# A ConvFFN that streams the sample's rows without spacer columns, four halo tokens, and a scaling moved by one product

**Profile.** How to read it: one execution, slowest core, us unless ns; L and a number is a source line. 1 busy time by engine, 2 the same in 40 slices (tenths; PEclk the granted TensorE clock), 3 DMA queues, 4 the chain that set the end, 5 groups by cost and what they waited for, 6 DMA issues and landing times.

```text
span 1785.4 us, 32635 instructions; the slowest of 8 cores (1776.0 to 1785.4 us)
## 1 busy us (share of the span) xinstructions
PE 1591.5 (89%) x11572; PEld 1008.8 (57%) x11572; DVE 1121.0 (63%) x2227; ACT 991.0 (56%) x1792; POOL 702.6 (39%) x951
## 2 busy tenths in 40 slices
PE   1378999859999999999996899987799999999998
PEld 1246666545555555555553566654566665656665
DVE  0236566648983698468922566674699369847972
ACT  1357677555673467247722767755466446726750
POOL 2145656533440344025412566654154134403430
PEclk9779999979999999999998999998899999999999
DMA  9993342254755475538396122106296669647836
GB/s 161 203 227 66 71 71 43 20 82 83 131 101 92 66 131 103 92 53 139 66 165 109 24 42 44 25 2 94 42 153 107 105 115 154 109 82 140 143 70 130
DMA packets 66381, 172.23 MB, mean 96 GB/s; under 512 B 12960, under 2 KB 31904, under 8 KB 65712
## 3 DMA queue, kind: packets, MB, share of 16 engines
q0 software_dynamic: 48224, 142.86, 49.4%
q1 hardware_dynamic: 18000, 27.29, 5.6%
HBM read 301.47 MB, written 11.49 MB: 175 GB/s over the span
## 4 chain that ended last, share of the span: by engine, by line
PE 80%; DVE 6%; DMA 5%; ACT 4%; issue 3%; another core or an unknown queue 1%; POOL 1%; DVEq 0%; ACTq 0%; SPq 0%; POOLq 0%
PE ps_ring L456 27%; PE ps_qkv L456 19%; PE ps_pv L697 17%; PE ps_scores L456 12%; DMA sb_XT<-xT 2%; ACT sb_OV L802 1%; DMA sb_OV<-w_ffn_out 1%; DMA sb_OV<-w_ada 1%; DMA sb_OV<-w_ffn_in 1%; PE ps_pv L609 1%; PE ps_pv L456 1%; DVE sb_OV L1016 1%; PE ps_scores L592 1%; DVE sb_OV L1097 1%
## 5 line engine op out<-in xcount | busy, mean ns | idle before, releaser
L456 PE MATMUL ps_ring<-sb_OV 128*128 128x256 bf16 (+5 forms) x3624 | 540.5, 307 | 46.1 <-DVE sb_XT L1061 17.1
L1291 POOL TENSOR_TENSOR sb_OV<-sb_OV 128x368 bf16<-128x368 f32 (+2 forms) x264 | 260.3, 987 | 543.8 <-ACT sb_OV L909 543.0
L456 PEld LDWEIGHTS ps_ring<-sb_OV 128*128 128x128 bf16 x3624 | 349.9, 101 | 214.6 <-issue 69.0
L456 PE MATMUL ps_qkv<-sb_OV 128*128 128x370 bf16 (+4 forms) x2016 | 356.4, 331 | 12.6 <-DMA sb_OV<-w_in 7.0
L697 PE MATMUL ps_pv<-sb_OV 128*128 128x368 bf16 (+2 forms) x2112 | 347.9, 327 | 15.8 <-DMA sb_OV<-w_ffn_out 8.1
L697 PEld LDWEIGHTS ps_pv<-sb_OV 128*128 128x128 bf16 x2112 | 208.0, 99 | 153.0 <-issue 23.7
L456 PEld LDWEIGHTS ps_qkv<-sb_OV 128*128 128x128 bf16 x2016 | 198.0, 99 | 152.9 <-issue 28.9
L456 PE MATMUL ps_scores<-sb_OV 128*128 128x370 bf16 (+2 forms) x1408 | 241.5, 324 | 0.0
L456 PEld LDWEIGHTS ps_scores<-sb_OV 128*128 128x128 bf16 x1408 | 137.4, 98 | 89.9 <-issue 0.2
L904 ACT ACTIVATE sb_OV<-ps_scores,sb_small 128x368 f32<-128x368 f32 (+2 forms) x176 | 117.1, 666 | 110.0 <-PE ps_scores L456 110.0
L904 ACT ACTIVATE sb_OV<-ps_ring,sb_small 128x368 f32<-128x368 f32 (+2 forms) x176 | 117.0, 666 | 103.0 <-PE ps_ring L456 103.0
(11 more groups left out here) (131 smaller groups left out, 1685.1 us busy)
## 6 DMA issues: line engine op xcount, KB each, us to landing
sb_OV<-w_ffn_in POOLq DMA_DIRECT2D x132, 512.0 KB, 6.6
sb_OV<-w_ffn_out POOLq DMA_DIRECT2D x48, 704.0 KB, 9.9
sb_OV<-w_ada POOLq DMA_DIRECT2D x48, 512.0 KB, 7.5
sb_XT<-xT SPq DMA_DIRECT2D x10, 1024.0 KB, 27.7
yT<-sb_XT SPq DMA_DIRECT2D x2, 2944.0 KB, 19.6
sb_OV<-w_in POOLq DMA_DIRECT2D x4, 1024.0 KB, 29.1
sb_OV<-w_out POOLq DMA_DIRECT2D x2, 2048.0 KB, 36.8
sb_OV<-w_in POOLq DMA_DIRECT2D x2, 1536.0 KB, 45.2
```

The lines of the kernel that those rows point to most:

```text
L456: ins = e.matmul(out, a, b, start=i == 0, stop=i == len(pairs) - 1)
L1291: e.tensor_tensor(actT[:, f, o:o + B.OW], conv[0][i][:, 0:B.OW], conv[1][i][:, 0:B.OW], ALU.mult)._wait_ge(*ACT_SILU.at((A.n, v))).then_in ...
```

**Starting point.**

| | before |
|---|---|
| time, median of 3 | 1785.29 us (1783.18 to 1787.13) |
| profiled execution, span of the slowest core | 1785.4 us (cores 1776.0 to 1785.4) |
| granted TensorE clock, both dies | 0.959 |
| busy: PE, weight loads | 1591.5 us (89%), 1008.8 us |
| busy: VectorE, ScalarE, GpSimd | 1121.0 us (63%), 991.0 us (56%), 702.6 us (39%) |
| chain that ended last | PE 80%, DVE 6%, DMA 5%, ACT 4% |
| matmuls (PE instructions) | 11572 |

**Computes.**

```python
def _layer(x, c, pos, attend, conv_prev, p):
    ...
    u = jax.nn.gelu(zu)
    ...
    s_out = _spatial_gate(u, vg, p['w_s'], p['b_s'])
    x = x + g_a * (jnp.concatenate([a_out, s_out], axis=-1) @ p['w_out'])
    h = _rmsnorm(x, p['g_ffn']) * (1 + sc_f) + sh_f
    hu = h @ p['w_ffn_in']                       # 1024 -> 2 x 2816
    ext = jnp.concatenate([conv_prev.astype(hu.dtype), hu], axis=1)
    conv = p['conv_b'] + sum(p['conv_w'][j] * ext[:, j:j + t] for j in range(CONV_W))   # CONV_W = 3
    gate, up = jnp.split(conv, 2, axis=-1)
    x = x + g_f * ((jax.nn.silu(gate) * up) @ p['w_ffn_out'])
    return x, k, v, vg, ext[:, -(CONV_W - 1):]
```

**Patch.** The sample's rows lie in the FFN's input and in the activations as 16 x 8 columns without empty ones. In the last sub-pass each up group of 8 matmuls becomes two groups into the same bank, one of W + 2 prompt columns and one of 128 sample columns, written with a stride into 16 x 10 slots; the down product streams W + 128 columns. The convolution still sweeps 160 columns. The passes' widths are split anew (for layer 0 from 390, 390, 390, 389, 389, 229 prompt columns to 387 five times and 242; for layer 1 from 368 five times and 208 to 366, 366, 365, 365, 365, 221). The halo tile passes 4 of its 128 tokens through u, the output projection and the add to x. VectorE scales the two pieces of the next pass behind products 2 and 4, not 1 and 3.

```diff
--- before.py
+++ after.py
@@ -74,7 +74,7 @@
         self.full = [B for B in self.blks if not B.kv_only]
         self.t0 = cols[0] * 128
         self.W = 128 * len(cols)
-        self.lo = 128 if self.blks[0].kv_only else 0
+        self.lo = 252 if self.blks[0].kv_only else 0
         self.samp = cols[-1] == 19
         self.pw = self.W - 128 if self.samp else self.W
         self.par = idx % 2
@@ -193,8 +193,8 @@
 
     def __init__(self, s, t0, W, samp, c0):
         self.s, self.t0, self.W, self.samp, self.c0 = s, t0, W, samp, c0
-        self.OW = W + (160 if samp else 0)
-        self.N = self.OW + 2
+        self.CW = W + (160 if samp else 0)
+        self.N = self.CW + 2
         self.XW = W + (128 if samp else 0)
 
 
@@ -222,9 +222,9 @@
 
 def ffn_passes(l):
     t0 = 255 if l == 0 else 384
-    total = NPT - t0 + 160
+    total = NPT - t0 + 144
     widths = [total // 6 + (1 if i < total % 6 else 0) for i in range(6)]
-    widths[5] -= 160
+    widths[5] -= 144
     out = []
     for p in range(3):
         out.append(Pass(l, p, t0, widths[2 * p:2 * p + 2], p == 2))
@@ -358,13 +358,14 @@
         cb = Carver()
         NWG, NWD, NCV = 5, 3, 3
         WG = [cb.take([8, 256], BF16) for _ in range(NWG)]
-        hF = cb.take([8, 784], BF16)
+        hF = cb.take([8, 792], BF16)
         hsave = cb.take([8, 2], BF16)
         assert cb.off <= at_tmp
         cb.off = at_tmp
-        tmpF = [cb.take([2, 392], F32) for _ in range(2)]
-        rstdF = cb.take([392], F32)
-        conv = [[cb.take([390], F32) for _ in range(NCV)] for _ in range(2)]
+        tmpF = [cb.take([2, 390], F32) for _ in range(2)]
+        rstdF = cb.take([390], F32)
+        conv = [[cb.take([408], F32) for _ in range(NCV)] for _ in range(2)]
+        assert cb.off <= at_wout
         assert cb.off <= at_wout
         cb.off = at_wout
         actT = cb.take([NF, 780], BF16)
@@ -678,8 +679,13 @@
 
                                 if A.turn(v) >= 3:
                                     e.wait_ge(*DVE_CONV.at((*A.before(v), half, 0)))
-                                group(up_bank(A, v, half)[:, 0:B.N], [(WG[n % NWG][:, k, half * 128:half * 128 + 128], hF[:, k, B.c0:B.c0 + B.N]) for k in range(8)]).then_inc(
-                                    *PE_UP.up((A.n, v, half)))
+                                ps, c1 = up_bank(A, v, half), B.c0 + B.W + 2
+                                wk = [WG[n % NWG][:, k, half * 128:half * 128 + 128] for k in range(8)]
+                                ins = group(ps[:, 0:B.W + 2], [(wk[k], hF[:, k, B.c0:c1]) for k in range(8)])
+                                if B.samp:
+                                    rows = ps[:, B.W + 2:B.W + 162].rearrange("p (s t) -> p s t", t=10)[:, :, 2:10]
+                                    ins = group(rows, [(wk[k], by_seq(hF[:, k, c1:c1 + 128])) for k in range(8)])
+                                ins.then_inc(*PE_UP.up((A.n, v, half)))
                     for m in range(8):
                         n = (3 * l + A.p) * 8 + m
                         e.wait_ge(*WD_IN[n % NWD].at(n))
@@ -694,7 +700,7 @@
                             for f in range(NF):
                                 if m == 0 and f in (0, NF - 2, NF - 1):
                                     e.wait_ge(*POOL_ACT.at((A.n, 2 * (NF - 3 if f == 0 else f) + B.s)))
-                                ins = e.matmul(PS[4 + u % 2][:, 0:B.OW], WD[n % NWD][:, f, :], actT[:, f, o:o + B.OW], start=f == 0, stop=f == NF - 1)
+                                ins = e.matmul(PS[4 + u % 2][:, 0:B.XW], WD[n % NWD][:, f, :], actT[:, f, o:o + B.XW], start=f == 0, stop=f == NF - 1)
                             ins.then_inc(*PE_DOWN.up((A.n, u)))
                         if not A.last and m in (1, 2):
                             if m == 1:
@@ -870,7 +876,8 @@
                         B, T = X, X.T
                         if T.idx >= 2:
                             e.wait_ge(*PE_WO.at((T.n - 2, 3)))
-                        e.activation(mixT[T.par][:, 0:4, B.b * 128:B.b * 128 + 128], heads(PVb[:, 0:512], 4, 128), AF.Copy)._wait_ge(*PE_TO.at(B.n)).then_inc(*ACT_MIX.up(B.n))
+                        c0, c1 = max(T.lo, B.b * 128), B.b * 128 + 128
+                        e.activation(mixT[T.par][:, 0:4, c0:c1], heads(PVb[:, 0:512], 4, 128)[:, :, 128 - (c1 - c0):128], AF.Copy)._wait_ge(*PE_TO.at(B.n)).then_inc(*ACT_MIX.up(B.n))
                     elif kind == "fq":
                         squares_ffn(passes[l][0], arg)
                     elif kind == "fn":
@@ -901,11 +908,11 @@
                                     e.activation(rows[:, :, 0:2], ccS[:, j, :].rearrange("p (s r) -> p s r", r=2), AF.Copy).then_inc(*ACT_CC.up((l, v, half, "in")))
                                     e.activation(cvs[:, j, :].rearrange("p (s r) -> p s r", r=2), ps[:, B.W:B.W + 170].rearrange("p (s t) -> p s t", t=10)[:, :, 0:2],
                                                  AF.Copy)._wait_ge(*ACT_CC.at((l, v, half, "in"))).then_inc(*ACT_CC.up((l, v, half)))
-                                e.activation(conv[half][A.turn(v) % NCV][:, 0:B.OW], ps[:, 2:B.N], AF.Identity, bias=conv_bT[:, l, j:j + 1], scale=conv_wT[:, l, 2, j:j + 1]).then_inc(
+                                e.activation(conv[half][A.turn(v) % NCV][:, 0:B.CW], ps[:, 2:B.N], AF.Identity, bias=conv_bT[:, l, j:j + 1], scale=conv_wT[:, l, 2, j:j + 1]).then_inc(
                                     *ACT_CONV.up((A.n, v, half)))
                         if v >= 1:
                             w = v - 1
-                            cg = conv[0][A.turn(w) % NCV][:, 0:A.subs[w % 2].OW]
+                            cg = conv[0][A.turn(w) % NCV][:, 0:A.subs[w % 2].CW]
                             e.activation(cg, cg, AF.Silu)._wait_ge(*DVE_CONV.at((A.n, w, 0, 0))).then_inc(*ACT_SILU.up((A.n, w)))
                     if not A.last:
                         nxt = passes[l][A.p + 1]
@@ -1046,7 +1053,8 @@
                         if T.idx >= 2:
                             e.wait_ge(*PE_WO.at((T.n - 2, 3)))
                         e.wait_ge(*ACT_U.at((T.n, 1)))
-                        e.tensor_tensor(mixT[T.par][:, 4:8, B.b * 128:B.b * 128 + 128], heads(PS[5], 4, 128), uT[T.par][:, :, B.b * 128:B.b * 128 + 128],
+                        c0, c1 = max(T.lo, B.b * 128), B.b * 128 + 128
+                        e.tensor_tensor(mixT[T.par][:, 4:8, c0:c1], heads(PS[5], 4, 128)[:, :, 128 - (c1 - c0):128], uT[T.par][:, :, c0:c1],
                                         ALU.mult)._wait_ge(*PE_Z.at(B.n)).then_inc(*DVE_GATE.up(B.n))
                     elif kind == "xadd":
                         T, N = X, X.W - X.lo
@@ -1100,13 +1108,10 @@
 
                         for i in range(2):
                             k, ts = 2 * j + i, by_seq(t[:, i, pw:w])
-                            rows = hF[:, k, c + pw:c + pw + 160].rearrange("p (s t) -> p s t", t=10)[:, :, 2:10]
+                            rows = by_seq(hF[:, k, c + pw:c + w])
                             e.tensor_tensor(ts, ts, mod_col(l, 32 + k, True), ALU.mult)._wait_ge(*DVE_NORM.at((A.n, q, j))).then_inc(*DVE_NORM.up((A.n, "s", j, i)))
                             ins = e.tensor_tensor(rows, ts, mod_col(l, 24 + k, True), ALU.add)._wait_ge(*DVE_NORM.at((A.n, "s", j, i)))
                         ins.then_inc(*DVE_NORM.up((A.n, "s", j)))
-                if w > pw:
-                    gaps = hF[:, :, c + pw:c + pw + 160].rearrange("p k (s t) -> p k s t", t=10)[:, :, :, 0:2]
-                    e.memset(gaps, 0.0).then_inc(*DVE_NORM.up((A.n, "gaps")))
 
             def front(A):
 
@@ -1121,7 +1126,7 @@
                     e.tensor_scalar(hF[:, :, c0:c0 + 2], hF[:, :, c0:c0 + 2], mcore[:, 0:1], None, ALU.mult).then_inc(*DVE_HALO.up((A.n, "front")))
                 c = A.W0 + A.W1
                 if A.last:
-                    e.wait_ge(*DVE_NORM.at((A.n, "gaps")))
+                    e.wait_ge(*DVE_NORM.at((A.n, "s", 3)))
                 e.tensor_copy(hsave[:, :, :], hF[:, :, c:c + 2])._wait_ge(*DVE_HALO.at((A.n, "front"))).then_inc(*DVE_HALO.up((A.n, "save"), 1))
                 e.wait_ge(*DVE_HALO.at((A.n, "save")))
                 e.tensor_copy(den[:, 0, 0:2], hsave[:, 0, :]).then_inc(*DVE_HALO.up((A.n, "h")))
@@ -1139,8 +1144,7 @@
                             e.scalar_tensor_tensor(xs, yb[:, 0:B.W], MOD[l][:, 40 + m, 0:1], xs, ALU.mult, ALU.add)._wait_ge(*PE_DOWN.at((A.n, u))).then_inc(*DVE_FX.up((A.n, u, "p")))
                             if m > 0:
                                 e.wait_ge(*DVE_FX.at((A.n, u - 2)))
-                            rows = yb[:, B.W + 2:B.W + 162].rearrange("p (s t) -> p s t", t=10)[:, :, 0:8]
-                            e.tensor_tensor(by_seq(tmpy), rows, mod_col(l, 40 + m, True), ALU.mult).then_inc(*DVE_FX.up((A.n, u, "g")))
+                            e.tensor_tensor(by_seq(tmpy), by_seq(yb[:, B.W:B.W + 128]), mod_col(l, 40 + m, True), ALU.mult).then_inc(*DVE_FX.up((A.n, u, "g")))
```

(13 more changed lines are left out.)

**Forecast.** TensorE was taken to set the end in both layers' FFNs. From 1785.3 us, 11 net for removed columns came off, 2.5 went back on, 1.5 for the halo came off: 1775.3, stated as 1776 us, range 1770 to 1782.

**Outcome.** Change in run time: +0.64%.

The changed kernel takes 1796.5 us (median of the four undisturbed executions, 1794.02 to 1800.38) against 1785.03 us before; the ratio is 1.0064, 95% interval 1.0045 to 1.0082. It is slower by about 11 us, outside the range of 1770 to 1782. (Executions in which the cores of one die ran disturbed at a lower clock are left out here and in every ratio.)

The account below looks back on a forecast made before the run.

Parts of the forecast that it names:

- the cost of the split: FFN up products: 704 sample matmuls of 128 columns, near 56 ns each, 2.5 ns each for splitting, 1.8 us.
- The prediction's rival: FFN up: the 704 narrow matmuls don't hide weight loads, take 78 ns: 15 us more, 1791 us; chance of slower 0.05.
- the new odd widths may cost 1 us: FFN matmuls in both layers: the passes' new odd column widths were allowed a loss of 1 us.
- Removed columns: FFN up and down matmuls: the sample's 32 empty columns leave TensorE's path, 7.0 us a layer, 14.0 us in all.
- VectorE as the new pace setter in layer 1: Layer 1's last sub-pass: convolution needs 4.98 us a pair against TensorE's 4.92; with layer 0 level, minus 1.5 us.
- The later scaling gains nothing: Down products: scaling moved behind product 4 holds up product 6 instead of 5; the 2.90 us stall brings no gain.
- Late weights in layer 0's last down products: Layer 0's last down products wait for weights by DMA, so shorter products gain nothing there: minus 1 us.
- The halo tile: Halo's output and u matmuls shrink from 128 to 4 columns: 192 by some 20 ns, up to 4 us; 1.5 taken.

Follow-up runs that it names:

- multiples of 16: Changed kernel with layer 1's widths 368, 368, 368, 368, 366, 210 and sample columns side by side in PSUM: ratio 0.9965, 1777 to 1780 us.

**Why the prediction was wrong.**

**The main cause.** The forecast was 1776 us, and 1796.5 us were measured. Two side effects are the cause: the sample's matmuls, whose output lies in slots and whose columns begin on an odd one, start 69 ns apart and not 56; and the stores of y, cut off a multiple of 64 bytes, delay the weights of layer 1's last pass. Together they cost 18 us by the medians (16 by the ratios to the kernel before, 1.0064 and 0.9974); without them the same change makes the kernel 0.26% faster. Cutting the stores of y at columns 720 and 1456 instead of 732 and 1462, with every matmul as it was, brought 1790.2 us; moving besides one or two columns between sub-passes so that the sample's columns begin on even ones, 1778.2 us. The kernel before took 1782.2 us beside these two.

**The step that failed first: the cost of the split.** The 704 new matmuls of 128 sample columns were to start near 56 ns apart, so that splitting them off would cost 1.8 us. Measured were 69 ns in both layers, so the split cost 704 x 13 = 9.2 us more. The 56 ns were right for such a matmul in itself: with the output side by side in PSUM 56 to 57 ns were measured, and with slots and even first columns 55 and 56. The prediction's rival, narrow matmuls that don't hide their weight loads and take 78 ns (1791 us), came nearer to the time by luck and isn't the cause: the number and the weights of the matmuls stayed the same in both of these kernels, and matmuls of 17 columns, with weights as wide, start 25 ns apart. What cost was an output in 16 runs of 8 fp32, together with an odd first column: the sample's input column in layer 0 (631; at 632 the cost was gone), its output column in layer 1 (225; at 226 it was gone). The prompt group just ahead went from an odd first input column to an even one in both moves (387 to 388, 365 to 364), and the runs don't separate that from the sample's own columns. The formula that the Trainium skill gives in "TensorE: Matmul & The Clock Gate" (Back-to-back issue gap), columns / 2.4 + 2.5 ns, gives an estimate of 55.8 ns for 128 columns, and these rows agree; the 81 ns that it gives there as sustained at 128 columns was met in no kernel here.

**The second step that failed: "the new odd widths may cost 1 us".** No row stood behind that term, and what the widths do to the stores wasn't in it. A pass stores its part of y in one large store, in rows of 732 and 730 columns for layer 1's first two passes. These rows in DRAM begin or end off a multiple of 64 bytes, which those of 736 columns didn't. The second large store then landed after 16 to 36 us instead of 9 to 17, and the weights for the last pass's up products, which flow at the same time, came late: 111.0 us of streaming in layer 1's last up stage (the up products of the pass that holds the sample) became up to 118.7. With the cuts of the stores moved and nothing else the stage took 111.0 us on all eight cores. The kernel before, with only such widths, was slower by 0.38% (0.23 to 0.52%) and its last up stage went from 108.09 us on all cores to 109.5 to 117.1. Alone such rows aren't slow: in both kernels a store in rows of 2928 bytes that had no weights beside it landed after 10.2 and 9.6 us. So the cost arises where the two flow together, and why isn't known. Whether begin, end or length of a row matters, and on which side, DRAM or SBUF, wasn't separated. The first large store, which begins at column 0 and only ends off a multiple, went from 15.6 to 18.5 us in the mean of the cores, the second, which begins off one too, from 13.8 to 26.2; that points to the begin. But the four small stores at the end, which begin off one as well, landed after 6 to 7 us as before. The Trainium skill's page "DMA: Bandwidth & Descriptors" (How a descriptor splits into AXI transactions) says that a descriptor that doesn't start on a 256-byte boundary fetches from the boundary below it, and that the unused bytes cost too; the fast rows at 2944 bytes (11.5 x 256) were off it as well, so that boundary isn't what tells fast from slow here.

**Removed columns: right.** The stages without the split shrank as the widths say: the up stages by 0.36 us in layer 0, those of layer 1 by 0.5 and, where no wait disturbed it, 0.3, the last down stage by 1.2 us. With both side effects gone the last up stages fell by 2.6 and 2.3 us against the kernel before.

**VectorE as the new pace setter in layer 1: wrong.** 4.98 us a pair of sub-passes were forecast for its convolution, which makes 107.4 us for layer 1's last up stage; with even first columns the stage took 105.76 us, TensorE's own pace, and with multiples of 16 104.82. The step that failed was the sum of durations and gaps: only a step that depends on the one before starts 0.65 us after it; the step after that starts 0.57 us on, before the other's recorded end (DVE, core 6, layer 1, with even first columns):

```profile
1640.83 0.62 DVE L1158 SCALAR_TENSOR_TENSOR sb_OV<-ps_scores,sb_small,sb_OV 128x382 f32<-128x382 f32 x1 [0.15 <-ACT sb_OV L912]
1641.48 0.62 DVE L1160 SCALAR_TENSOR_TENSOR sb_OV<-ps_scores,sb_small,sb_OV 128x382 f32<-128x382 f32 x1
1642.05 0.62 DVE L1158 SCALAR_TENSOR_TENSOR sb_OV<-ps_scores,sb_small,sb_OV 128x382 f32<-128x382 f32 x1
1642.70 0.62 DVE L1160 SCALAR_TENSOR_TENSOR sb_OV<-ps_scores,sb_small,sb_OV 128x382 f32<-128x382 f32 x1
```

**The later scaling gains nothing: right in the mechanism, not to the microsecond.** The stall that VectorE's scaling causes in layer 0's second pass moved from down product 5 to 6 and went from 2.90 to 2.76 us. But that down stage became 1.7 us shorter, a gain that the forecast didn't have. Windows (PE busy, granted clock, DMA share, GB/s), core 5 of the kernel before:

```profile
747.00:750.00 3.00, 0.10 (x2) 1.00 0.01 0
750.00:754.00 4.00, 4.00 (x16) 0.61 0.97 163
```

and core 6 of the kernel after:

```profile
754.00:758.00 4.00, 1.24 (x8) 1.00 0.27 55
758.00:762.00 4.00, 4.00 (x26) 1.00 0.00 0
```

After the stall of 2.90 us the clock was granted at 1.2 GHz for 3.4 us; after that of 2.76 us it stayed at 2.4 GHz, on seven cores of eight. Over all kernels profiled here it fell after the stall of 2.9 us on 16 cores of 16, and after that of 2.8 us on 2 of 48. Whether the length of the stall or its place did it wasn't tried.

**Late weights in layer 0's last down products: not settled.** Shorter products were to gain nothing there, since they wait for weights by DMA; 1 us was taken off for it. In the mean of the cores they wait 6.9 us for DMA and VectorE where they waited 7.4, and from the first of them to the last 68.5 us pass instead of 70.0. But in the kernel before with other widths in layer 1 alone, whose layer 0 is the same, it was 68.1 us, so the difference lies within what one kernel shows.

**The halo tile: not seen.** 1.5 us were forecast. Its matmuls shrank to 34 ns each, but in front of them TensorE waits for the load of `w_in`, 9.8 us on core 6, and the two stretches with attention changed by -0.3 and +0.7 us in the mean. What was removed seems not to have been on the path; with 7 us between the cores of one execution 1.5 us can't be ruled out.

**What stays open.** With both side effects gone the timed gain is 0.26% (0.15 to 0.36%), 4 to 5 us, where the traces' stages without attention show 11 us less in the mean of the cores, 1.7 of them by the clock as told above. The slowest cores of the two profiled executions differ by 10.3 us (1785.4 and 1775.1), the medians taken beside each other by 4.0 (1782.2 and 1778.2); the kernel before was profiled in an earlier series, in which its median was 1785.0. None of it was followed further. Moving the columns brought 12 us where the 13 ns explain 9.2; the stages show 10.2, and the rest is open.

**What to carry to other kernels.**

When a change alters tile widths, list everything else that takes its addresses from them: here a store that isn't on the path at all, cut off a multiple of 64 bytes, delayed the weight loads of the next pass and cost 4 to 6 us. Where a matmul writes short runs into slots, keep its first input and output columns even, and those of the group ahead, and read the distance between the starts of single matmuls, since one column more or less decided 13 ns of 56 here. Time a new widths table alone in the old kernel before judging what was built on it.

**What the hardware showed that was not expected.**

- Matmuls of 128 columns with an output of 16 runs of 8 fp32 in slots of 10: 69 ns apart with the first input column odd (631) or the first output column odd (225), 55 to 56 with both even, and 56 to 57 side by side with either odd (inputs at 631 and 588, outputs at 276 and 255). The input of the group ahead began on an odd column in both slow cases.
- Stores of 2.9 MB in rows of 2928 and 2920 bytes landed after 10 to 36 us, the same part of y in rows of 2880 and 2944 bytes after 9 to 21 us. The quickest of the former, at 10.2 us, had no weight loads beside it.
- A stall of TensorE of 2.90 us was followed by 3.4 us at 1.2 GHz on every core, one of 2.76 us, a product later, on one core of eight.
